# Attention's values: from split products in the projection to fp32 products inside linear attention

### Which function is being tuned?

```
h    = rmsnorm(x, g)
proj = h @ w_in[layer]               # ..., a_v 256, ..., b_i 256, ..., c_v 512 columns
o_a, s_gla  = gated_linear(q, k, v=a_v, log_a)        # GLA, 4 heads of 32 x 64
o_b, s_hgrn = gated_linear(q, k, v=b_i, log_f)        # HGRN2, 4 heads of 64 x 64
o_c = dilated_attention(q, k, v=c_v)                  # softmax attention, 8 heads of 64
x   = x + concat(o_a, o_b, o_c) @ w_out[layer]
x   = x + channel_mixer(rmsnorm(x, g2))
```

### What was edited?

The second half of the values leaves stage 2. `NV` falls from 8 to 4 units ahead of the jobs; four further units (`w_v[L, 4:8]`) are loaded behind the features and used as they are, in fp32, without a split.

The normed rows are now written over `X` itself, so that they are still there during linear attention; softmax attention's values are then plain fp32 products of `X` with these units, in five pieces (`late_values`), which stand between the steps of linear attention where idle products stood. Pieces 0, 1, 2 and 4 are token tiles of the prompt (8 products of 128 x 512 each); piece 3 is the samples' tile, whose 64 rows are made as two products of 256 columns into the two halves of the partitions. ScalarE copies each piece to `V`.

The residual itself is fetched again: in layer 0 from the input, in layer 1 from a DRAM tensor `x_kept`, to which SP stores each chunk after the first channel mixer. VectorE in layer 1 waits for these stores (`x_spilled`) before it writes over `X`, and ahead of the output projection's adds for the fetch (`x_back`), which SP issues once the last late product is done.

The wait for `S0` moves from the head of linear attention into its first pass. The samples' scores of the passes 1 and 2 move to PSUM banks 2 and 7, and the block products of these passes are packed into banks 4 and 5, so that banks 6 and 7 are free for late pieces. The store of `ov_p` moves behind linear attention.

```diff
-NV = 8
-U_IN = NV + NFEAT
+NV = 4
+N_SPLIT_IN = NV + NFEAT
+U_IN = N_SPLIT_IN + NV
+LATE = 5
+N_VAL = TT + 1 + LATE
+LATE_TILE, LATE_BANK = (0, 1, 2, TT, 3), (3, 0, 3, 7, 6)
...
-        ATS_AT = (0, 4 * P // 2, 4 * P // 2)
+        ATS = [[ps[0:NS, 4 + h, 0:NS] for h in range(4)]] + [[ps[0:NS, 2 + 5 * h, 0:NS] for h in range(2)]] * 2
+        ATS_READ = [[(range(4), ps[0:NS, 4:8, 0:NS])]] + [[(range(1), ps[0:NS, 2:3, 0:NS]), (range(1, 2), ps[0:NS, 7:8, 0:NS])]] * 2
...
@@ SP
+            def keep_residual(u):
+                for c in range(3) if u == 0 else (u + 2,) if u < KC - 2 else ():
+                    sp.wait_ge(out_evac, pf_ffn(0) + KC + c + 1)
+                    sp.dma_start(x_kept[:, c], X[:, c, :]).then_inc(x_spilled, 16)
...
+                for u in range(NV):
+                    s = slot_for(n)
+                    sp.dma_start(ring[:, s, 0:1024], d["w_v"][L, NV + u]).then_inc(w_land[s], 16)
+                    n += 1
...
                 for u in range(2, R):
                     slot_for(n + u)
+                sp.dma_start(X, x_kept if L else d["x"]).then_inc(x_back, 16)
...
@@ GpSimd
-                    nc.gpsimd.tensor_tensor(Pl[:, c, :], sq[:, c % 4, :], Ph[:, c, :], ALU.subtract).then_inc(h_ready, 1)
+                    nc.gpsimd.tensor_tensor(Pl[:, c, :], X[:, c, :], Ph[:, c, :], ALU.subtract).then_inc(h_ready, 1)
...
-                pool.wait_ge(v_ready, 10 * (L + 1))
+                pool.wait_ge(v_ready, N_VAL * L + TT + 1)
                 pool.dma_start(d["ok_p"][L], QK[:, 4:8, 0:SEQ]).then_inc(stored_kv, 16)
-                pool.dma_start(d["ov_p"][L], V[:, 0:TT, 512:1024]).then_inc(stored_kv, 16)
...
                 pool.dma_start(d["os_hgrn_s"][L], S0[:, 1:3, :, :]).then_inc(stored_s, 16)
+                pool.wait_ge(v_ready, N_VAL * (L + 1))
+                pool.dma_start(d["ov_p"][L], V[:, 0:TT, 512:1024]).then_inc(stored_kv, 16)
...
@@ ScalarE
-                exps(0, FIRST)
+                exps(0, FIRST[:EARLY])
+                late_values(0)
+                exps(0, FIRST[EARLY:])
+                late_values(1)
                 copy_kdt(0)
                 exps(0, REST[:SOON])
+                late_values(2)
                 for ct in range(CT):
                     exps(ct, REST[SOON:])
+                    if ct == 1:
+                        late_values(3)
...
                         exps(ct + 1, FIRST[EARLY:])
+                    if ct == 1:
+                        late_values(4)
...
@@ TensorE
+                def late_values(n, ks):
+                    if LATE_TILE[n] < TT:
+                        parts = [(ps[:, LATE_BANK[n], :], LATE_TILE[n] * P, 0)]
+                    else:
+                        parts = [(ps[NS * h:NS * h + NS, LATE_BANK[n], 0:256], SEQ, 256 * h) for h in range(2)]
+                    for k in ks:
+                        for out, t, c in parts:
+                            w = out.shape[-1]
+                            op = nc.tensor.matmul(out, X[:, k, t:t + out.shape[0]], late_w[k // 2][:, k % 2 * 512 + c:k % 2 * 512 + c + w],
+                                                  start=k == 0, stop=k == KC - 1, skip_group_check=True)
+                    if KC - 1 in ks:
+                        op.then_inc(v_half, 1)
...
-                pe.wait_ge(s0_in[0], 16 * (L + 1))
-                pe.wait_ge(s0_in[1], 16 * (L + 1))
...
                 pe.wait_ge(dve_job, (L + 1) * DVE_N[-1])
+                pe.wait_ge(act_job, L * ACT_N[-1] + ACT_N[NJ - 2])
+                late_values(0, range(KC))
                 pe.wait_ge(act_job, (L + 1) * ACT_N[-1])
-                idle_products(18, 3)
+                late_values(1, range(KC))
                 turn_kd(0)
-                idle_products(6, 3)
+                pe.wait_ge(v_ready, N_VAL * L + TT + 1 + 1)
+                late_values(2, range(KC))
...
-                            if n % TT == TT - 1:
-                                idle_products(1, 3)
...
-                    idle_products(*((10, 1, NS) if ct else (2, 3)))
+                    if ct:
+                        idle_products(10, 1, NS)
...
                         pe.wait_ge(orinv_ready, 4 * L + (2, 3)[ct - 1])
-                        idle_products(10, 1, NS)
+                        if ct == 1:
+                            late_values(3, range(KC))
+                        else:
+                            idle_products(10, 1, NS)
                         pe.wait_ge(mixl_ready, 4 * L + (2, 3)[ct - 1])
...
-                        idle_products(3, 3)
+                        if ct == 1:
+                            late_values(4, (j,))
+                        else:
+                            idle_products(3, 3)
...
+                    elif ct == 1:
+                        late_values(4, range(SUB, KC))
                     else:
+                        pe.wait_ge(as_ready, CT * L + ct + 1)
                         idle_products(6, 2)
+                    if ct:
+                        pe.wait_ge(as_ready, CT * L + ct + 1)
                     state_products(heads[:2])
...
+                        pe.wait_ge(s0_in[0], 16 * (L + 1))
+                        pe.wait_ge(s0_in[1], 16 * (L + 1))
...
@@ VectorE
+                if L:
+                    dve.wait_ge(x_spilled, 16 * (KC + 1))
                 for c in range(KC):
-                    if c == 4:
-                        dve.wait_ge(h_odd, 5 * L + 1)
-                    if c > 4:
-                        dve.wait_ge(h_ready, L * (2 * KC - 1) + c - 4)
-                    v.scalar_tensor_tensor(sq[:, c % 4, :], X[:, c, :], vec(L, "g_mix")[:, c:c + 1], rinv,
+                    v.scalar_tensor_tensor(X[:, c, :], X[:, c, :], vec(L, "g_mix")[:, c:c + 1], rinv,
...
+                dve.wait_ge(x_back, 16 * (L + 2))
```

More of the change, by code:

```diff
@@ L75 @@
 RING0 = [0, U_IN + U_OUT + EXPERTS[0] * U_EXP]
-NVU = NV - 2
+NVU = NV - 1
 UD0 = [0, NVU + U_OUT + EXPERTS[0] * U_EXP]
@@ L940, in _, with late_values @@
                     nc.scalar.activation(LB[:, 20:24], LB[:, 24:28], ACT.Exp).then_inc(lb_exp, 1)
[L942 to L947, removed]
+                for u in range(2, NV + 1):
+                    hi(u)
+                for tt in range(TT + 1):
+                    act.wait_ge(v_half, N_VAL * L + tt + 1)
                     rows = P if tt < TT else NS
[L949 removed]
+                    if L and tt == 0:
                         act.wait_ge(stored_kv, 16 * (2 + 2 * NB))
[L952 to L953 removed]
+                    nc.scalar.activation(V[0:rows, tt, 0:512], ps[P - rows:P, tt, :], ACT.Copy).then_inc(v_ready, 1)
+                def late_values(n, L=L):
+                    act.wait_ge(v_half, N_VAL * L + TT + 2 + n)
+                    if n == 3:
+                        for h in range(2):
+                            op = nc.scalar.activation(V[0:NS, TT, 512 + 256 * h:768 + 256 * h], ps[NS * h:NS * h + NS, LATE_BANK[n], 0:256], ACT.Copy)
+                    else:
+                        op = nc.scalar.activation(V[:, LATE_TILE[n], 512:1024], ps[:, LATE_BANK[n], :], ACT.Copy)
+                    op.then_inc(v_ready, 1)
                 for n, (kind, i) in enumerate(JOBS):
[L955 removed]
+                    if HAS_W[n] and NV + sum(HAS_W[:n]) + 1 < N_SPLIT_IN:
                         hi(NV + sum(HAS_W[:n]) + 1)
@@ new lines, in _ @@
+                for u in range(NV):
+                    w = split_unit(ring_n, 2)
+                    ring_n += 1
+                    for kk in range(2):
+                        k = 2 * u + kk
+                        if k == 0:
+                            pe.wait_ge(h_odd, 5 * L + 1)
+                        else:
+                            pe.wait_ge(h_ready, L * (2 * KC - 1) + k)
+                        for tt in range(TT + 1):
+                            t = tt * P if tt < TT else T - P
+                            h = [x[:, k, t:t + P] for x in (Ph, Pl)]
+                            for m, (x, y) in enumerate(((0, 0), (0, 1), (1, 0))):
+                                op = nc.tensor.matmul(ps[:, tt, :], h[x], w[y][:, kk, :],
+                                                      start=k == 0 and m == 0, stop=k == KC - 1 and m == 2)
+                            if k == KC - 1:
+                                op.then_inc(v_half, 1)
+                    if u < NV - 1:
+                        op.then_inc(unit_done, 1)
@@ L1369, in _ @@
                     op.then_inc(pe_job, 1)
-                pe.wait_ge(s0_in[0], 16 * (L + 1))
-                pe.wait_ge(s0_in[1], 16 * (L + 1))
+                late_w = [landed(ring_n + u) for u in range(NV)]
+                ring_n += NV
+                def late_values(n, ks):
[9 more added lines that the diff above has]
+                    if KC - 1 in ks:
+                        op.then_inc(v_half, 1)
                 def turn_kd(ct, L=L):
@@ L1925, in _ @@
                 for n, (kind, i) in enumerate(JOBS):
-                    if HAS_W[n] and NV + sum(HAS_W[:n]) + 1 < U_IN:
```

(1 more changed line is left out.)

73 lines of the change are left out of this document (32 added, 41 removed).

### What did one profiled run look like?

One profiled execution on the slowest core, in us unless ns is written; L12 is line 12 of the kernel. 1 busy time (PEld: TensorE's weight loads), 2 busy tenths in 40 slices (PEclk: granted clock), 3 DMA queues, 4 the chain that ended last, 5 costly groups with the idle time before them and its releaser, 6 DMA issues.

```text
span 2053.6 us, 37811 instructions
## 1 busy us (share of the span) xinstructions
PE 1925.8 (94%) x15803; PEld 1696.1 (83%) x15803; DVE 992.6 (48%) x1403; ACT 829.8 (40%) x1193; POOL 295.1 (14%) x346
## 2 busy tenths in 40 slices
PE   6999788999999999999999788999889999999997
PEld 5999777669999999998899777669777777777875
DVE  5244564544433223325144564553356666767664
ACT  3344321563322112222344322462245565656664
POOL 2000543220100000002000443220300111011100
PEclk9999988999999999999999988999989999999998
DMA  5452200974564356522452200973447788777774
GB/s 189 162 196 72 98 1 5 406 290 156 192 241 150 96 208 245 183 74 62 155 203 98 98 1 3 377 322 106 148 163 283 266 287 277 285 268 284 282 264 118
DMA packets 79953, 375.57 MB, mean 183 GB/s; under 512 B 10161, under 2 KB 10577, under 8 KB 72497
## 3 DMA queue, kind: packets, MB, share of 16 engines
q1 hardware_dynamic: 72528, 354.47, 47.6%
q0 software_dynamic: 7296, 19.23, 3.2%
HBM read 357.21 MB, written 84.37 MB: 215 GB/s over the span
## 4 chain that ended last, share of the span: by engine, by line
PE 83%; DVE 6%; DMA 4%; ACT 3%; POOL 2%; issue 2%; POOLq 0%; SPq 0%; ACTq 0%; DVEq 0%
PE ps L1286 38%; PE ps L1764 17%; PE ps L1771 6%; PE ps L1336 4%; PE ps L1302 4%; PE ps L1280 3%; DMA scratch<-vcache 2%; PE ps L1401 2%; DVE expert_weights_lo L2323 1%; PE ps L1576 1%; ACT expert_weights_hi L1206 1%; DVE scratch L1910 1%; PE ps L1596 1%; PE ps L1435 1%; DMA normed_or_mixed<-s_hgrn 1%
## 5 line engine op out<-in xcount | busy, mean ns | idle before, releaser
L2323 DVE TENSOR_TENSOR expert_weights_lo<-weight_ring,expert_weights_hi 128x1408 fp32r<-128x1408 f32 (+1 forms) x141 | 203.3, 1475 | 100.9 <-ACT expert_weights_hi L1206 100.4
L1206 ACT ACTIVATE expert_weights_hi<-weight_ring 128x1408 fp32r<-128x1408 f32 (+1 forms) x144 | 178.1, 1262 | 98.3 <-PE ps L1764 98.3
L1286 PE MATMUL ps<-ffn_in_hi,weights_hi 128*128 128x288 f32 x704 | 209.6, 298 | 4.9 <-DVE weights_lo L2195 3.3
L1286 PE MATMUL ps<-ffn_in_lo,weights_hi 128*128 128x288 f32 x704 | 208.7, 296 | 0.0
L1286 PE MATMUL ps<-ffn_in_hi,weights_lo 128*128 128x288 f32 x704 | 207.9, 295 | 0.0
L1286 PE MATMUL ps<-proj_in_hi,proj_weights_hi 128*128 128x288 f32 x608 | 184.0, 303 | 0.0
L1764 PE MATMUL ps<-expert_weights_hi,item_in_hi 128*128 128x352 f32 x512 | 172.6, 337 | 9.3 <-DVE expert_weights_lo L2323 5.6
L1286 PE MATMUL ps<-proj_in_lo,proj_weights_hi 128*128 128x288 f32 x608 | 179.5, 295 | 0.0
L1286 PE MATMUL ps<-proj_in_hi,proj_weights_lo 128*128 128x288 f32 x608 | 178.9, 294 | 0.0
L1764 PE MATMUL ps<-expert_weights_lo,item_in_hi 128*128 128x352 f32 x512 | 166.3, 325 | 0.0
L1764 PE MATMUL ps<-expert_weights_hi,item_in_lo 128*128 128x352 f32 x512 | 166.1, 324 | 0.0
(11 more groups left out here) (352 smaller groups left out, 4373.6 us busy)
## 6 DMA issues: line engine op xcount, KB each, us to landing
weight_ring<-w_gu_moe SPq DMA_DIRECT2D x89, 704.0 KB, 6.7
ok_s<-kcache SPq DMA_DIRECT2D x16, 2032.0 KB, 10.2
ov_s<-vcache SPq DMA_DIRECT2D x16, 2032.0 KB, 9.8
weight_ring<-w_dn_moe SPq DMA_DIRECT2D x55, 512.0 KB, 5.9
residual<-w_gu_moe SPq DMA_DIRECT2D x39, 704.0 KB, 7.0
weight_ring<-w_gu SPq DMA_DIRECT2D x44, 512.0 KB, 3.7
weight_ring<-w_feat SPq DMA_DIRECT2D x38, 512.0 KB, 3.7
residual<-w_dn_moe SPq DMA_DIRECT2D x33, 512.0 KB, 4.4
```

The source lines that it names most:

```text
L1206: nc.scalar.activation(EWh[:, j % NW, 0:w], slot[:, 0:w], ACT.Copy).then_inc(ew_hi, 1)
L1286: op = nc.tensor.matmul(out, x, y, start=k == 0 and n == 0, stop=k == kn - 1 and n == 2)
L2323: v.tensor_tensor(EWl[:, j % NW, 0:w], slots[q][:, 0:w], EWh[:, j % NW, 0:w], ALU.subtract).then_inc(ew_split, 1)
```

### How fast was the old version?

| | |
|---|---|
| median of 3 runs | 2054.07 us (2045.57 to 2056.16) |
| span of the profiled execution | 2053.6 us |
| TensorE busy in it | 1925.8 us, 94% |
| mean granted TensorE clock | 0.964 of full speed |

### What was expected?

The prediction took TensorE's program and its standstills as the bound (83% of the chain). Terms -54.0 + 0.3 + 0.1 + 4.7 - 2.8 + 5.0 = -46.7 on 2053.6 gave 2006.9, so 2007 us; 80% range 1996 to 2024.

### What happened to the run time?

The edit saved 2.3% of the run time.

The kernel after took 2007.2 us (median of 4 runs, 1997.7 to 2010.8) against 2054.8 before (four runs, one more than ahead of the prediction): a ratio of 0.977, 95% interval 0.973 to 0.980. Run again later on another occasion it took 2002.6 (2002.4 to 2005.7; ratio 0.975, 0.973 to 0.977). The forecast was 2007.

The account below looks back on a forecast made before the run.

Parts of the forecast that it names:

- second half of the values, with the seam: Values' stage: 120 products fewer per layer, 27.4 us, less about 0.4 waiting for PSUM copies before the first job: -54.0.
- rows over `X`: VectorE's norm in the values' stage: waits go, but GpSimd's work beside the multiplications stays, so counted as nothing.
- stall: TensorE's wait for split weights in layer 0's values: expected to stay; 5 us less if it vanished with its slow stretch.
- layer 1's residual stores: VectorE's first multiplication in layer 1 now waits for the last chunk's store: +0.3 (0 to +2).
- head: Linear attention, last job to samples' sums: late pieces replace waits and filler, 26.1 us against 26.4 and 25.7: +0.1.
- pass 1, pieces 3 and 4: Linear attention's pass 1: late pieces replace idle products, one more VectorE instruction; 2.3 us per layer, +4.7.
- clock, all passes: End of pass 1: piece 4 fills part of the pauses, raising the granted clock: -2.8 (-8.8 to +4).
- softmax attention: `ov_p`'s store now falls into this DMA-busy stage: 2.5 us per layer, +5.0 (0 if the stage is TensorE's).
- sum: All terms together: -46.7 us on a span of 2053.6, giving 2006.9; with 0.5 for the runs' median, 2007.
- Rivals 1 and 4: Head: other engines bound it, late pieces not hidden, 2028 to 2048, 12%; late records at slow clock throughout, 2069, 6%.
- rival 1: Head: GpSimd, ScalarE, VectorE are the bound, late pieces not hidden; 2028 if half is paid, 2048 if all; 12%.
- third rival: Late records: weight loads run in line with the products instead of hidden, +26, 2033; 4%.

Follow-up runs that it names:

- after_again: The kernel after, unchanged, run again on the same chip as the runs beside it: 2002.6 us (2002.4 to 2005.7), ratio 0.975.
- s0_alone: The kernel before, with only TensorE's two waits for `S0` moved behind pass 0's first two state products: 2053.6 against 2052.1 us, ratio 1.001.
- s0_back: The kernel after, with TensorE's two waits for `S0` put back at the head of linear attention: 2023.0 us, against 2002.6 for the unchanged kernel after.
- ov_early: The kernel after, with the store of `ov_p` issued by SP between the first two cache pieces and the rest: 1994.9 us, ratio 0.972.

### Why was the prediction right, point by point?

| term | predicted | measured, profile against profile |
|---|---|---|
| second half of the values, with the seam | -54.0 | -28.5 and -27.0 |
| rows over `X` | 0 | 0: stall 3.6 us, as before |
| layer 1's residual stores | +0.3 | 0.0 |
| head | +0.1 | -0.4 and +0.2 |
| pass 1, pieces 3 and 4 | +4.7 | +1.5 and +1.5 up to VectorE's sum; the whole pass +0.7 and +0.2, clock included |
| clock, all passes | -2.8 | with pass 1: +2.2 where 1.9 was predicted |
| softmax attention | +5.0 | +2.4 and +2.2 |
| sum | -46.7 | -48.9 |

**The sum.** The hit to 0.2 us is luck. The span came out 2.2 us below its forecast; to get from the span to the time I added 0.5, the distance from one execution's span to the median of other runs, while every run that has both numbers lies 1.7 to 1.9 us above its own span. The two errors offset each other, and the same program had a median of 2002.6 on another occasion. What the record supports is a gain of 48 to 52 us, where the forecast had 47.

**The values.** Right, with a smaller seam (0.05 us, not 0.4). Layer 0 gained 1.5 more since the first profile has no slow stretch behind the stall; after_again has it, and there both layers give 27.0. The stall stayed, but I put it down to GpSimd's work beside the four multiplications alone. The chain shows the lower bounds and the zeroing between these and the split, and changing VectorE's and ScalarE's order was enough to remove it.

**The residual stores.** VectorE's first multiplication in layer 1 begins 5.28 us after the last residual chunk's addition began, as in the earlier trace rows (943.63 to 948.91):

```profile
921.39 0.75 DVE L2297 TENSOR_TENSOR residual<-residual,ps 128x576 f32<-128x576 f32 x1 [3.92 <-PE ps L1325]
...
926.67 1.55 DVE L1979 SCALAR_TENSOR_TENSOR residual<-residual,vectors,scratch 128x576 f32<-128x576 f32 x2 [1.60 <-ACT scratch L933]
```

What it waits for is ScalarE's L933, as before; the last store had landed at 925.94, 0.7 us ahead.

**The head.** The length was right to 0.2 us, the late records took 0.429 us each, and the other engines were 4.9 us ahead of the sums where I had said 4. What I had wrong is what the length means. I priced the new products against the waits and filler that they replaced, as if the head's length were its price. It is not: the state updates in pass 0 come at the pace of GpSimd, ScalarE and VectorE, 45 us after the last job, and the head can be 5 us shorter for nothing. In the kernel after TensorE has come level with that chain, so the pieces were nearly free and the next 6 us are not. Rivals 1 and 4 did not come, though what rival 1 says of the bound holds for the kernel before, as s0_alone shows; s0_back shows what rival 4 would need, a pause ahead of the pieces. The third rival fell with the records: L1418 in the chain is 16 records in 6.87 us, its loads hidden. The Trainium skill, TensorE: Matmul & The Clock Gate, Part 3 (packing small matmuls), says in one line that a load overlaps running matmuls only where its row group differs; the trace does not agree with that line. The same section also has a load pulled ahead where it goes to a background weight buffer, which would fit these records, and which the prediction left out; no run here can tell where a load goes.

**Pass 1 and the clock.** Piece 3 took 3.60 us where 3.9 was predicted, side by side as said. The term was somewhat too large: 2.3 us per layer were put on the path, and from the turn to VectorE's sum 1.5 were measured in both layers, piece 3's excess and piece 4's first product among them. Behind the sum pass 1 is 0.9 and 1.3 us shorter than before. This is the clock: in layer 0 the first outputs take 1.09 us (L1556) where they took 1.98 (L1487), in layer 1 the last two groups of outputs take 0.87 and 0.91 where they took 1.50 and 1.62, with a granted clock of 0.50 in before and 1.00 in after, 1.2 and 2.4 GHz. For layer 0, before and then after:

```profile
313.54 1.98 PE ps L1487 x16
```

```profile
287.96 1.09 PE ps L1556 x16
```

So in pass 1 it gave back 2.2 of the 2.8, in this pair of executions. The sum has nothing for the other passes, only its range has: pass 0 is 1.2 us longer in both layers, pass 2 3.6 longer in one and 4.7 shorter in the other. That they add up to little is luck; since the passes of the same program differ by 6 us in one layer between two executions, a gain or loss of a few microseconds from the clock can't be read from one profile of each.

**Softmax attention.** 2.4 and 2.2 us were measured where 2.5 was worked out from bytes, and ov_early took them away again. `ov_p` landed 17.6 us after its issue, at 353.9, and ScalarE's first rounding of mixed outputs came at 372.9, so it did not wait for it.

### What carries over to other kernels?

A wait in the table has the price that the next wait leaves of it: before a wait is counted as a gain, follow the other engines to the next point where TensorE needs them, here 45 us on. Work can be put into such a stretch at almost no cost up to the point where TensorE is level with them, and from there each microsecond is paid in full; so the move that makes the room and the work that fills it have to be measured together. A store moved to make room for work elsewhere should land in a stretch where DMA is idle, not beside a stage that lives on DMA.

### What did the runs show of the hardware?

- The granted clock of one program is not the same in two executions: layer 0's passes took 118.3 and 112.3 us, with 1.2 and 2.4 GHz in the same stretch from 306 to 313 us. Pass 1 took 37.7 us in every execution that had no stretch at 1.2 GHz in it, and 39.3 to 42.6 in the others with the late pieces.
- A pause of 5.8 us ahead of work without gaps cost more than itself: the 32 records behind it took 16.47 us in one layer and 15.46 in the other instead of 13.73, at 1.2 GHz for part of them.
- Two products on different halves of the partitions run side by side: 32 records of 256 columns took 3.60 us, 0.1125 each; a record of 512 columns over the full height took 0.429, so by an estimate at one rate per column, a record of 256 alone would have taken 0.215.
